# Conditioning row products of an encoder step, spread over four column groups of TensorE

## What was changed

The eight contraction blocks of a row half are no longer summed in one place. The stationary operand is padded with zeros to 32 columns (`CSP`), and block k is multiplied on column group k % 4 of the array, whose output lies in the 32 partitions from 32 * (k % 4) of the same PSUM bank; so partitions 0, 32, 64 and 96 (and the ones behind them for the second stream) each hold the sum of two blocks. `keep_row` copies all 128 partitions, and the turning matmul contracts over them with a 128 x 2 matrix `SEL` of ones and zeros, made by VectorE from the identity, which adds the four partial rows. The tiles are now taken two at a time, so a step has four matmuls in four different groups; the second half is issued as tiles 4 and 5 behind step 0 and tiles 6 and 7 behind step 1.

```diff
-        CS = at("CS", [P, KD, 2])
+        CSP = at("CSP", [P, KD, COLS])
+        SEL = at("SEL", [P, 2])
...
-        ROW = at("ROW", [2, KD // GAIN_ROWS, HS], F32, ckv0)
+        ROW = at("ROW", [P, KD // GAIN_ROWS, HS], F32, ckv0)
...
                     if before == "gain":
-                        sp.wait_ge(ada_done, m + 1)
+                        sp.wait_ge(ada_done, m // 2 + 1)
...
             def first_gain(n):
 
-                g = PLACE[("gain", n)]
+                groups = P // COLS
                 r = n % GAIN_ROWS
-                loaded(pe, g)
-                for i in range(2):
-                    k = 2 * r + i
-                    mm = pe.matmul(PS[0:2, ROW_BANK, :], CS[:, k, :], RAW[g % NRAW][:, i * HS:(i + 1) * HS],
-                                   start=k == 0, stop=k == KD - 1)
+                for m in (n, n + 1):
+                    loaded(pe, PLACE[("gain", m)])
+                for k in range(2 * r, 2 * r + groups):
+                    tile = RAW[PLACE[("gain", n + k % groups // 2)] % NRAW]
+                    mm = pe.matmul(PS[k % groups * COLS:(k % groups + 1) * COLS, ROW_BANK, :], CSP[:, k, :],
+                                   tile[:, k % 2 * HS:(k % 2 + 1) * HS], start=k < groups, stop=k >= groups)
                 mm.then_inc(ada_done, 1)
...
-                    mm = pe.matmul(PS[:, SUMS, 2 * n:2 * n + 2], ROW[0:2, q, c * P:(c + 1) * P], IDENT[0:2, 0:2],
+                    mm = pe.matmul(PS[:, SUMS, 2 * n:2 * n + 2], ROW[:, q, c * P:(c + 1) * P], SEL[:],
                                    start=True, stop=True)
...
-            pe.wait_ge(ident_loaded, 16)
+            pe.wait_ge(selected, 1)
...
-            for n in range(GAIN_ROWS):
+            for n in range(0, GAIN_ROWS, 2):
                 first_gain(n)
...
-                for n in {0: (4,), 1: (5, 6, 7)}.get(k, ()):
+                for n in {0: (4,), 1: (6,)}.get(k, ()):
                     first_gain(n)
...
-            act.activation(CS[:].rearrange("p k s -> p (k s)"), vec(V_C, 2 * KD), ACT.Silu).then_inc(c_ready, 1)
+            act.wait_ge(consts_set, 3)
+            act.activation(CSP[:, :, 0:2], vec(V_C, 2 * KD).rearrange("p (k s) -> p k s", s=2), ACT.Silu).then_inc(c_ready, 1)
...
-                act.wait_ge(ada_done, GAIN_ROWS * (q + 1))
-                act.activation(ROW[0:2, q, :], PS[0:2, ROW_BANK, :], ACT.Copy).then_inc(row_kept, 1)
+                act.wait_ge(ada_done, GAIN_ROWS // 2 * (q + 1))
+                act.activation(ROW[:, q, :], PS[:, ROW_BANK, :], ACT.Copy).then_inc(row_kept, 1)
...
+            dve.memset(CSP[:], 0.0).then_inc(consts_set, 1)
             dve.wait_ge(vec_loaded, 16)
+            dve.wait_ge(ident_loaded, 16)
+            dve.tensor_reduce(SEL[:], IDENT[:].rearrange("p (j c) -> p c j", c=COLS)[:, 0:2, :], AX_X, ALU.add).then_inc(selected, 1)
```

More of the change, by code:

```diff
@@ L76 @@
 GAIN_ROWS = 4
+COLS = 32
 NO = NS - W
@@ L288, in build @@
         c_ready = sem("c_ready")
+        selected = sem("selected")
         squared = sem("squared")
```

## What the kernel has to compute

```python
def layer(x, c, pos, past_latent, past_k_rope, conv_prev, w_ada, b_ada, norm_mix_g, w_in, ...):
    mod = jax.nn.silu(c) @ w_ada + b_ada          # (1024) @ (1024, 6144), for two streams
    sh1, sc1, g1, sh2, sc2, g2 = jnp.split(mod[:, None, :], 6, axis=-1)
    h = rms_norm(x, norm_mix_g) * (1 + sc1) + sh1
    mix, latent, k_rope_new, conv_state = hybrid_mixer(h, ...)   # h @ w_in, attention, convolution, w_out
    x = x + g1 * mix
    h = rms_norm(x, norm_ffn_g) * (1 + sc2) + sh2
    ff = (jax.nn.silu(h @ w_gate) * (h @ w_up)) @ w_down
    x = x + g2 * ff
    return x, latent, k_rope_new, conv_state
```

## The kernel as it stood

| | |
|---|---|
| time, median of 3 runs | 404.21 us (403.85 to 405.59) |
| profiled execution: its time, span of its slowest core | 404.83 us, 403.3 us |
| TensorE busy | 343.3 us, 85% |
| VectorE busy | 219.4 us, 54% |
| ScalarE busy | 137.3 us, 34% |
| GpSimd busy | 90.2 us, 22% |
| DMA | 85.80 MB, mean 213 GB/s |
| row products (line 505) in the chain that ended last | 4% of the span |

### Profiler output for the unedited kernel

The page is one execution under the profiler, slowest core; times in us unless marked ns, Lnnn a source line. Parts: engine busy times, 40 slices in busy tenths (PEclk is TensorE's granted clock), DMA queues, the critical chain, the costliest instruction groups (busy, mean ns, idle before and its releaser), DMA issues.

```text
span 403.3 us, 6795 instructions; the slowest of 8 cores (398.5 to 403.3 us)
## 1 busy us (share of the span) xinstructions
PE 343.3 (85%) x2300; PEld 308.3 (76%) x2300; DVE 219.4 (54%) x354; ACT 137.3 (34%) x278; POOL 90.2 (22%) x45
## 2 busy tenths in 40 slices
PE   6939999219999984359899979999999999999992
PEld 2136589119999963358788878889999999999991
DVE  0070296994888699998889988373331210000102
ACT  1180453005522396333776643752111110000001
POOL 0000000000010479971324425222322200001110
PEclk9968999857899899587899999998888888899997
DMA  6999983360736994458613134999999998878201
GB/s 175 330 341 336 286 276 94 119 203 3 217 99 189 303 323 151 142 197 258 209 55 107 54 104 143 306 337 332 319 345 329 314 298 292 271 261 253 85 0 54
DMA packets 23987, 85.80 MB, mean 213 GB/s; under 512 B 2825, under 2 KB 3401, under 8 KB 23441
## 3 DMA queue, kind: packets, MB, share of 16 engines
q1 hardware_dynamic: 23954, 85.37, 65.8%
HBM read 84.66 MB, written 0.70 MB: 212 GB/s over the span
## 4 chain that ended last, share of the span: by engine, by line
PE 61%; DVE 17%; issue 16%; ACT 4%; DVEq 1%; DMA 0%; ACTq 0%; SPq 0%
PE PS L526 30%; PE PS L826 10%; DVE JUNK L1116 5%; PE PS L505 4%; DVE EARLY_JUNK L1116 3%; PE PS L605 2%; PE PS L559 2%; PE PS L533 2%; PE PS L560 2%; PE PS L561 2%; DVE RC L1375 2%; PE PS L804 1%; PE PS L724 1%; DVE MP L1353 1%; ACT XA L1059 1%
## 5 line engine op out<-in xcount | busy, mean ns | idle before, releaser
L1477 POOL TENSOR_TENSOR PROD<-RAW,COND 128x1024 f32<-128x1024 f32 x32 | 83.3, 2612 | 112.7 <-DMA RAW<-w_ada 58.1
L526 PE MATMUL PS<-H,RAW 128*128 128x132 f32 x640 | 85.3, 305 | 0.5 <-ACT H L1076 0.3
L526 PEld LDWEIGHTS PS<-H,RAW 128*128 128x128 f32 x640 | 84.7, 218 | 1.0 <-issue 1.0
L1116 DVE SCALAR_TENSOR_TENSOR JUNK<-RAW,COND 128x1024 f32<-128x1024 f32 x32 | 63.8, 1994 | 1.3 <-DVE MOD L1125 0.2
L826 PE MATMUL PS<-AB,RAW 128*128 128x132 f32 x352 | 43.3, 287 | 0.0
L826 PEld LDWEIGHTS PS<-AB,RAW 128*128 128x128 f32 x352 | 42.8, 201 | 0.0
L1450 DVE TENSOR_TENSOR AB<-PS,SL 128x132 f32<-128x132 f32 x20 | 5.9, 295 | 63.7 <-PE PS L526 63.7
L526 PEld LDWEIGHTS PS<-HO,RAW 128*128 128x128 f32 x288 | 35.5, 199 | 0.9 <-issue 0.8
L526 PE MATMUL PS<-HO,RAW 128*128 128x134 f32 (+1 forms) x288 | 35.9, 287 | 0.0
L862 ACT ACTIVATE PROD<-PROD 128x1024 f32<-128x1024 f32 x32 | 33.5, 1048 | 6.6 <-POOL PROD L1477 6.5
L526 PE MATMUL PS<-CN,RAW 128*128 128x132 f32 x96 | 16.2, 337 | 17.1 <-DVE QR L1339 17.1
(11 more groups left out here) (155 smaller groups left out, 524.5 us busy)
## 6 DMA issues: line engine op xcount, KB each, us to landing
RAW<-w_ada SPq DMA_DIRECT2D x48, 512.0 KB, 9.7
RAW<-w_gu SPq DMA_DIRECT2D x44, 512.0 KB, 7.9
RAW<-w_down SPq DMA_DIRECT2D x22, 512.0 KB, 5.3
RAW<-w_in SPq DMA_DIRECT2D x18, 512.0 KB, 4.4
XK<-x_slots SPq DMA_DIRECT2D x4, 1024.0 KB, 21.2
RAW<-w_out SPq DMA_DIRECT2D x8, 512.0 KB, 3.4
RAW<-w_uq SPq DMA_DIRECT2D x8, 384.0 KB, 5.0
RAWK<-w_in SPq DMA_DIRECT2D x3, 512.0 KB, 11.4
```

What stands on the lines that cost most here:

```text
L526: mm = pe.matmul(dst, RAW[raw_of(s)][:, k * P:(k + 1) * P], t, start=k == 0, stop=k == len(tokens) - 1)
L1116: dve.scalar_tensor_tensor(junk_of(n)[:], RAW[g % NRAW][:], 1.0, COND[:, st, :], ALU.mult, ALU.mult, accum_out=MOD[:, tile_of(n), st:st + ...
L1477: pool.tensor_tensor(products_of(n)[:], RAW[g % NRAW][:], COND[:, 1, :], ALU.mult).then_inc(ada_product, 1)
```

## Forecast, written ahead of the run

Up to 45 us the prediction saw no peak, only a chain from arriving tiles through row products to input products. 3.2 + 4.3 = 7.5 us, less some 0.7, gave 6.8 us gained: 397.4 us, range 394.5 to 401.5.

## Timing with the edit

The kernel now needs 2.2% less time.

The changed kernel took 396.27 us (median of 10 runs, 394.23 to 397.93), the kernel before 405.31 us beside it (10 runs): ratio 0.978, interval 0.976 to 0.981. The profiled execution took 396.56 us; its slowest core has a span of 394.6 us for 403.3 us before. Executions in which one die shows a lower granted clock and takes some per cent longer are left out of every ratio in this document.

What follows compares the result with a forecast made beforehand.

Steps and rivals of the forecast that it cites:

- nothing but the chain through the row products binds there: Up to 45 us: no engine at a peak, a chain from arriving tiles to input products; gain reaches the end nearly whole.
- The first half gains 3.2 us: Input products begin near 24.5 instead of 27.69 us, as the first slots are there only at about 22.0 us.
- The landing at 22.0 us: First slots, asked for at 6.67 us with fastest landing 15.3 us, are there 2 us before ScalarE rounds them now.
- The second half gains 4.3 us: Row products ahead of the second row copy: 7.2 us become 1.8 to 3.6, a gain of 3.6 to 5.4 us.
- the doubt whether pairs of records hold the groups back: Second half: each matmul is two records on one group, in order, so a factor of 2 to 4, not 4.
- 0.7 us off for tiles 6 and 7 and for later waits: Deduction of some 0.7 us from the 7.5 us gain: tiles 6 and 7 wanted together and sooner, and later waits.
- The other side: Row products: groups do not overlap in fp32, their length stays, time about 404.6 us; within 0.5% was given 0.12.

## Afterwards

### Why the prediction held, and which of its terms were off

The forecast was 397.4 us in a range of 394.5 to 401.5; measured were 396.27 us, 0.978 of the time before. The gain was forecast too small, though: 6.8 us off 404.21 us, where 9.0 us off 405.31 us were measured. That the forecast time lies only 1.1 us from the measured one is in part luck, since the kernel before took 1.1 us more beside the changed one than in the three runs that the forecast started from. The main cause is that fp32 matmuls on four different groups of 32 array columns stream at the same time. With the same code on one group the row products took their old length (16 records 9.92 us, then 3.62 and 3.62 us for eight each) and the kernel took 0.996 of its old time; with four groups they took 3.64, 1.07 and 1.06 us and the kernel 0.978.

- **That nothing but the chain through the row products binds there, and that the gain lasts to the end.** Right. Averaged over the cores the second row copy moved from 44.4 to 36.2 us, the start of the projection by 9.1 us, and the time of the slowest core by 9.0 us.

- **The first half gains 3.2 us, whatever the overlap, because the first slots land at about 22 us.** Right in size and in reason. The input products begin at 24.1 for 27.2 us on average, 3.1 us, although the row copy is 4.9 us earlier; ScalarE has a wait of 2.12 us for the slots that it did not have, and waits 1.8 to 2.9 us on every core. With two groups instead of four the row copy came 1.2 us later and the input products 0.1 us. The landing at 22.0 us was taken from the fastest landing of any slot transfer on one core; the eight cores of the profile began to round the slots between 20.3 and 22.8 us.

- **The second half gains 4.3 us, since the two records of an fp32 matmul follow each other on their group in order, so a factor of 2 to 4.** This term was too small: it measured 5.1 us, as 17.2 us from the start of the input products to the second row copy became 12.2 us (unrounded 17.24 and 12.17), and 17.3 with one group. What failed is the doubt whether pairs of records hold the groups back: two groups gave 3.62 / 1.91 = 1.9 and four 3.62 / 1.06 = 3.4, near the number of groups. In the trace four records begin within 0.07 us and each round of four follows 0.85 us behind the last, so the second record of a pair does not hold up the other groups. In the Trainium skill, the page TensorEngine Tiling (Array Packing), section Tiling Modes (Key Properties), says that different tiles can do their weight loads and matmuls in parallel; this case's trace agrees, with eight loads in 0.20 us. The same page of the Trainium skill, section Theoretical Speedup, gives up to 4 times for a dimension of at most 32; the 3.4 measured here agrees with that as an upper bound.

- **0.7 us off for tiles 6 and 7 and for later waits.** Not paid. The row products of tiles 6 and 7 have no wait for a transfer in front of them. Instead 0.9 us were gained behind the row copy: 0.5 of them in the products on the core's own slots (the 48 records on `RAWK`), which took 8.0 us on average before and 7.5 us after. Their granted clock shows it on the profiled cores. The stretches from 89.6 us of before, and from 79.6 us of after (columns: stretch, length, busy time of each engine with its records, granted clock, share of the DMA engines, GB/s):

```profile
89.60:92.00 2.40, 2.40 (x11) 2.40 (x12) 2.34 (x5) 0.00 (x0) 0.00 (x0) 0.50 0.21 75
92.00:94.00 2.00, 2.00 (x11) 2.00 (x11) 0.84 (x2) 0.39 (x3) 0.00 (x0) 0.50 0.00 0
94.00:96.00 2.00, 2.00 (x15) 2.00 (x15) 0.00 (x0) 0.13 (x1) 0.00 (x0) 0.77 0.00 0
```

```profile
79.60:82.00 2.40, 2.40 (x11) 2.40 (x12) 2.34 (x5) 0.00 (x0) 0.00 (x0) 0.50 0.17 70
82.00:84.00 2.00, 2.00 (x13) 2.00 (x13) 0.84 (x2) 0.38 (x3) 0.00 (x0) 0.63 0.00 0
84.00:86.00 2.00, 2.00 (x20) 2.00 (x19) 0.00 (x0) 0.62 (x5) 0.00 (x0) 1.00 0.00 0
```

  Both begin at a granted clock of 0.50 (the 1.2 GHz level; 1.00 is 2.4 GHz) behind 16.5 us in which TensorE waited. Before, the clock is still 0.50 at 94 us and reaches 1.00 within the stretch from 94 to 96 us; after, it leaves 0.50 within the stretch from 82 to 84 us and is at 1.00 from 84 us. Worked out from the shares of 0.77 and 0.63, it rose about 5.3 us after the start before and 3.9 us after. Why it rose sooner was not taken apart. From the first record of these products to the start of the last it was 7.9 us on average before, 7.9 with one group or two in both halves and 7.8 with four in the first half only, but 7.1 with four in the second half only and 7.4 in both profiles of the changed kernel.

- **The other side: the groups do not overlap in fp32 and the time is 404.6 us.** It did not come: the groups overlap in fp32. It fits what one group does (0.996).

What stays open: with four groups in the second half alone the kernel had 0.978 too, with four in the first half alone 0.987. The two would make 0.965 together. At the start of the projection, on the average of the cores, the second half alone brought 6.8 us and the first alone 3.4 us, both together 9.1 us in the first pair of profiles and 8.3 us on a second chip (there against one group on the chip of the two others). One thing that bears on it is the start of the input products on each core, which now follows a transfer: in the profile of the changed kernel on a second chip it lay between 23.5 and 26.9 us, with the second half alone between 26.4 and 27.2 us. So the core that started last there had next to nothing of the first half's gain. This is not the whole of it: that core ended at 380.6 us and the one that started first, 3.4 us sooner, at 379.6 us, so most of an early start was lost again later, and where was not taken apart. The first profile of the changed kernel spreads less (22.9 to 25.4 us).

### What to carry to other kernels

Products with few stationary columns on a chain are worth spreading over column groups where the partial sums can be added by a matmul that is there anyway: here the 16 records of the second half were done 3.4 times faster, for 0.44 us of early work on VectorE (0.27 us of clearing, 0.17 us for the selecting matrix). Before counting the gain, ask for each place what stands next in line; the first half of the shortened work here ran into a transfer asked for at 6.5 us, so its row copy came 4.9 us earlier on average and the input products only 3.1 us. An engine that idles long in its program order behind one result (16.17 us here) marks the product to shorten first.

### What the runs showed of the hardware that was not expected

- An fp32 matmul with 32 stationary columns and 512 moving ones leaves two records; on four column groups a round of four records took 0.85 us in the first half, as long as one record alone in the same stretch of the kernel before (up to 16.5 us), and in the second half eight records took 3.62, 1.91 and 1.06 us on one, two and four groups.
- The turning matmul with 128 partitions of contraction for 2 cost nothing measurable behind the second row copy: 0.95 us for eight records, where 2 and 32 partitions took 1.05 us (behind the first row copy the pace of TensorE differs, and it took 1.84 us on six cores and 1.02 us on two); the copy of 128 partitions took 0.60 us for 0.59 us.
- After the same wait of 16.5 us TensorE stayed at a granted clock of 0.50 for about 5.3 us in the kernel before and 3.9 us in the changed one (on the profiled cores); the stage was 0.5 us shorter on the average of the cores.
